# SyncE issues every DMA transpose, and ScalarE's copies in the mixer change their order

### What is the reference?

```python
x = x + 0.5 * rms_norm(swiglu(rms_norm(x, ffn1_pre_g), ffn1_w_in, ffn1_w_out), ffn1_post_g)   # 1024 -> 2*2816 -> 1024
h = rms_norm(x, mix_pre_g)
q, k, v, g_out, f_low, p_in, xq, gates = split(h @ w_in)          # 7184 columns
log_a = log_sigmoid(f_low @ w_fu + b_f) / 16
o  = gla_chunked(q * 128**-0.5, k, v, log_a)                      # state per 64 frames, 4 heads
ya = (rms_norm(o) * silu(g_out)) @ w_up_gla
yb = (multiscale_pool(p_in, w_pool) * pool_scale) @ w_up_pool     # windows 2, 4, 8, 16
yc = memory_cross_attention(xq, rms_norm(mem), w_mem_kv) @ w_up_xattn   # 256 memory tokens, 4 heads
merged = sigmoid(gates[0]) * ya + sigmoid(gates[1]) * yb + sigmoid(gates[2]) * yc
x = x + rms_norm(merged @ w_o, mix_post_g)
x = x + 0.5 * rms_norm(swiglu(rms_norm(x, ffn2_pre_g), ffn2_w_in, ffn2_w_out), ffn2_post_g)
x = rms_norm(x, final_g)
```

### What does the change do?

- DMA transposes are issued by SyncE (turn in sync_program), between its stores of weights, gains and outputs; ScalarE issues none.
- by_dma names more units: the first FFN of units 2 to 7 is now turned by DMA instead of by TensorE.
- In the mixer, TensorE projects one more block of values ahead of the last scores, reads the last block of memory after the keys' transposes, and ScalarE copies value(1, 1) ahead of exps(3) and the first keys, block by block, ahead of attended(3).
- In the first tile, the pool's maps are multiplied into w_up_pool (fold) with the first unit's chunks of groups 4 and 5 instead of the second unit's.
- kept_at: the first group of w1_in is stored at its first use instead of the second; up_gla and its gates at the second use instead of the fourth; the pool's gates at the third use instead of the second.

The diff, cut to its core:

```diff
...
             if name in ("w1_in", "w2_in"):
-                return 1 if c0 % DFF < (12 if name == "w1_in" else 4) * 128 else 0
-            if name == "up_gla" or name == "w_in" and 4112 <= c0 < 5136:
-                return 3
-            if name == "up_xattn" or name == "w_in" and c0 >= 6160:
+                return 1 if (2 if name == "w1_in" else 0) <= c0 % DFF // 128 < (12 if name == "w1_in" else 4) else 0
+            if name == "up_xattn" or name == "w_in" and c0 >= 5136:
                 return 2
-            if name == "w_in" and (c0 >= 5136 or c0 in (1536, 512, 2048, 2560)):
+            if name == "up_gla" or name == "w_in" and (c0 >= 4112 or c0 in (1536, 512, 2048, 2560)):
                 return 1
...
 
-            return stage == "mix" and u != 0 or stage == "ffn2" and u != 1
+            return u >= 2 or (stage, u) in (("mix", 1), ("ffn2", 0))
 
...
             n = u // 2
-            return hT_in[u % 2][b], 16 * (max(2 * n, 1) if stage == "mix" else 2 * n + 1)
+            return hT_in[u % 2][b], 16 * {"ffn1": 3 * n - 1, "mix": max(3 * n, 1), "ffn2": 3 * n + 1}[stage]
 
...
                 sp.dma_start(out=y[n * 128:(n + 1) * 128, :], in_=xres[:, s, :]).then_inc(y_out[s], 16)
+
+            def turn(stage, u, blocks):
+
+                c0 = (u % 2) * U
+                for b in blocks:
+                    sp.wait_ge(dve_done, V["hb", stage, u, b])
+                    sp.dma_start_transpose(out=hT[:, :, c0 + b * 128:c0 + (b + 1) * 128], in_=hbuf[:, b, :]).then_inc(
+                        hT_in[u % 2][b], 16)
 
...
                 first += ffn[0]
+                keep_weights(first)
+                if by_dma("mix", 2 * m):
+                    turn("mix", 2 * m, range(NB))
+                keep_weights(first + 3)
+                load_gain(gain_no(m, "pre2"))
+                turn("mix", 2 * m + 1, (0, 1))
+                keep_weights(first + 4)
+                turn("mix", 2 * m + 1, (2,))
+                keep_weights(first + 5)
+                turn("mix", 2 * m + 1, (3,))
                 keep_weights(first + 12)
-                load_gain(gain_no(m, "pre2"))
                 load_gain(gain_no(m, "post2"))
+                keep_weights(first + 25)
+                turn("ffn2", 2 * m, (0, 1))
+                keep_weights(first + 26)
+                turn("ffn2", 2 * m, (2,))
+                keep_weights(first + 27)
+                turn("ffn2", 2 * m, (3,))
                 first += 44
...
                 load_gain(gain_no(m, "final"))
+                if by_dma("ffn2", 2 * m + 1):
+                    turn("ffn2", 2 * m + 1, range(NB))
                 if m + 1 < ntiles:
                     load_gain(gain_no(m, "pre1_next"))
+                keep_weights(first + 18)
+                if m + 1 < ntiles:
+                    turn("ffn1", 2 * m + 2, range(NB))
                 first += ffn[1]
-                keep_weights(first)
                 for h in range(2):
...
                     if h == 1:
+                        if m + 1 < ntiles:
+                            turn("ffn1", 2 * m + 3, range(NB))
                         keep_weights(first + 4)
...
                             values(6)
-                    if kv and h == 1 and g in (4, 5) and jj in (2, 3):
+                    if kv and h == 0 and g in (4, 5) and jj in (2, 3):
                         slab[0] = ib + 1
...
                     elif b >= 2 and by_dma(st, u1):
-                        pe.wait_ge(dve_done, V["y", "mix", u1, 1, b])
+                        prev = ("mix", u1) if f == 2 else ("ffn2", u1 - 2)
+                        pe.wait_ge(dve_done, V["y", prev[0], prev[1], 1, b])
                     elif b == 2:
...
                 project_t(2, wv, 0, "v", 0, 1)
+                after("v", u, 2, 0)
+                project_t(4, wv, 1, "v", 1, 1)
                 after("v", u, 1, 0)
...
                 scores(3, 1, 0)
-                after("v", u, 2, 0)
-                project_t(4, wv, 1, "v", 1, 1)
                 read_memory(1, 6)
...
                 P["slab used", ik] = P.n
-                read_memory(3, 3)
 
...
                     elif c == 1:
-                        after("kt", u)
+                        after("kt", u, 1)
                     else:
...
                 keys_t(1, 7)
-                after("kt", u)
+                read_memory(3, 3)
+                after("kt", u, 0)
                 update(0)
...
                     act_done, A.tick("hT", stage, u, b))
-
-            def transpose_in(stage, u, b):
-
-                c0 = (u % 2) * U
-                act.wait_ge(dve_done, V["hb", stage, u, b])
-                act.dma_start_transpose(out=hT[:, :, c0 + b * 128:c0 + (b + 1) * 128], in_=hbuf[:, b, :]).then_inc(
-                    hT_in[u % 2][b], 16)
 
...
                         jj = j - groups(f)[g][0]
-                        if h == 1 and g in (4, 5) and jj in (2, 3):
+                        if h == 0 and g in (4, 5) and jj in (2, 3):
                             at = [n for n, slab in enumerate(plan) if slab == ("up_pool", 0, 4, (g - 4) * 512, 512)][0]
...
                     for b in trailing(kv, f, i):
-                        if by_dma(st, u1):
-                            transpose_in(st, u1, b)
-                        else:
+                        if not by_dma(st, u1):
                             evac_hT(st, u1, b, (base + 6 + b % 2) % 8, hT, U)
...
                         for b in (b0, b0 + 1):
-                            if by_dma(nxt, un):
-                                transpose_in(nxt, un, b)
-                            else:
+                            if not by_dma(nxt, un):
                                 evac_hT(nxt, un, b, out_bank(st, 1, b), hT, 0)
...
 
-                def next_hT(b):
-                    transpose_in(nx, un, b)
-
                 def exps(b, b0, b1):
...
                 pooled(2, 3)
-                next_hT(0)
                 exps(1, 6, 7)
...
                 value(1, 0, 0)
-                next_hT(1)
                 exps(2, 5, 3)
...
                 value(0, 1, 2)
-                next_hT(2)
+                value(1, 1, 4)
                 exps(3, 1, 0)
-                value(1, 1, 4)
                 attended(1, 6)
...
                 mult(0)
-                next_hT(3)
                 attended(2, 5)
...
                 mult(3)
+                act.wait_ge(pe_done, P["kt", u, 0])
+                for b in range(2):
+                    act.activation(out=kt[:, b, :], in_=psum16((4 + 5) % 8)[:, b * 512:(b + 1) * 512], func=AF.Copy).then_inc(
+                        act_done, A.tick("kt", u, b))
                 attended(3, 3)
-                act.wait_ge(pe_done, P["kt", u, 0])
-                act.activation(out=kt[:, 0:2, :].rearrange("p b d -> p (b d)"), in_=psum16((4 + 5) % 8), func=AF.Copy).then_inc(
-                    act_done, A.tick("kt", u))
 
```

### What does the profiler show before the change?

The page is one execution under the profiler, slowest core; times in us unless marked ns, Lnnn a source line. Parts: engine busy times, 40 slices in busy tenths (PEclk is TensorE's granted clock), DMA queues, the critical chain, the costliest instruction groups (busy, mean ns, idle before and its releaser), DMA issues.

```text
span 3246.9 us, 46188 instructions; the slowest of 8 cores (3216.4 to 3246.9 us)
## 1 busy us (share of the span) xinstructions
PE 3129.0 (96%) x15656; PEld 1457.3 (45%) x15656; DVE 1366.6 (42%) x1926; ACT 1187.2 (37%) x2371; POOL 465.3 (14%) x537
## 2 busy tenths in 40 slices
PE   6989999999899999999999999999999999999998
PEld 2434444444444444444444444444444444444443
DVE  2214657421421475741152166664133227575313
ACT  4214636321421363631241155553134126373313
POOL 1011414100000040400000022210000003030000
PEclk8999999999999999999999999999999999999999
DMA  9899999977982567583253354444145154434323
GB/s 172 148 174 222 138 203 156 175 165 140 230 218 83 173 142 183 135 201 87 104 162 143 127 156 128 152 124 149 69 157 175 57 176 131 156 117 157 96 85 136
DMA packets 228948, 479.18 MB, mean 148 GB/s; under 512 B 69616, under 2 KB 173680, under 8 KB 196464
## 3 DMA queue, kind: packets, MB, share of 16 engines
q0 software_dynamic: 138448, 355.52, 45.1%
q1 hardware_dynamic: 31136, 106.03, 9.8%
q10 hardware_dynamic: 59136, 14.69, 3.0%
HBM read 480.42 MB, written 72.35 MB: 170 GB/s over the span
## 4 chain that ended last, share of the span: by engine, by line
PE 85%; DMA 7%; ACT 4%; issue 2%; DVE 2%; ACTq 0%; DVEq 0%; SPq 0%; POOL 0%; POOLq 0%
PE ps L496 84%; DMA wring<-ffn_w_out 2%; DMA wring<-ffn_w_in 1%; ACT state L1306 1%; DMA wring<-w_up_gla 1%; DMA wring<-wscr 1%; ACT uT L1209 1%; DMA xres<-x 1%; DMA y<-xres 1%; ACT hbuf L1350 1%; PE ps L509 0%; DMA wscr<-wring 0%; DVE state L1643 0%; DVE uT L1570 0%; ACT state L1024 0%
## 5 line engine op out<-in xcount | busy, mean ns | idle before, releaser
L496 PE MATMUL ps<-hT,wring 128*128 128x512 bf16 x8704 | 1949.1, 380 | 25.3 <-ACT uT L1189 10.6
L496 PEld LDWEIGHTS ps<-hT,wring 128*128 128x128 bf16 x8704 | 846.4, 98 | 1045.3 <-issue 55.6
L496 PE MATMUL ps<-wring,uT 128*128 128x512 bf16 x3328 | 725.3, 380 | 14.4 <-DMA wring<-ffn_w_out 12.8
L1477 DVE TENSOR_TENSOR uT<-satmp,ps 128x512 bf16<-128x512 f32 x352 | 241.5, 687 | 916.0 <-PE ps L496 866.7
L1063 ACT ACTIVATE satmp<-ps 128x512 f32<-128x512 f32 x352 | 209.5, 597 | 867.9 <-PE ps L496 864.1
L496 PEld LDWEIGHTS ps<-wring,uT 128*128 128x128 bf16 x3328 | 325.5, 98 | 408.0 <-issue 19.8
L478 POOL DMA_DIRECT2D wring<-wscr x282 | 157.7, 559 | 1978.2 <-PE ps L496 1854.8
L1392 DVE TENSOR_TENSOR ybuf<-ps,gbuf 128x512 f32<-128x512 f32 x192 | 132.4, 691 | 412.3 <-ACT state L1017 409.2
L1017 ACT ACTIVATE state<-ps 128x512 bf16<-128x512 f32 x192 | 114.7, 597 | 483.1 <-PE ps L496 472.9
L496 PE MATMUL ps<-uT,wring 128*128 128x512 bf16 x1024 | 253.6, 380 | 6.9 <-DMA wring<-w_up_gla 6.8
L1337 ACT ACTIVATE satmp<-ps 128x512 f32<-128x512 f32 x192 | 113.8, 597 | 375.7 <-DVE uT L1676 137.8
(11 more groups left out here) (119 smaller groups left out, 1692.3 us busy)
## 6 DMA issues: line engine op xcount, KB each, us to landing
wring<-wscr POOLq DMA_DIRECT2D x208, 1024.0 KB, 6.1
wscr<-wring SPq DMA_DIRECT2D x44, 1024.0 KB, 10.1
wring<-w_in POOLq DMA_DIRECT2D x30, 1024.0 KB, 15.9
wring<-ffn_w_in POOLq DMA_DIRECT2D x24, 1024.0 KB, 17.7
wring<-wscr POOLq DMA_DIRECT2D x46, 512.0 KB, 5.9
wring<-wscr POOLq DMA_DIRECT2D x28, 768.0 KB, 5.1
xres<-x SPq DMA_DIRECT2D x32, 512.0 KB, 9.5
y<-xres SPq DMA_DIRECT2D x32, 512.0 KB, 6.7
```

Of the source, the lines that this page charges most:

```text
L496: return pe.matmul(out, lhsT=lhsT, rhs=rhs, start=start, stop=stop)
L1477: dve.tensor_tensor(out=uT[:, j, h * U:(h + 1) * U], in0=satmp[:, i % 2, :], in1=psb[(base + 2 * (i % 3) + 1) % 8][:], op=ALU.mult).then_i ...
```

### How long did it take before?

| | before |
|---|---|
| time, median of 3 runs (us) | 3250.36 (3250.35 to 3469.01) |
| the profiled execution's own time (us) | 3248.44 |
| its span, slowest core (us) | 3246.9 (the eight cores: 3216.4 to 3246.9) |
| mean granted TensorE clock, cores | 0.990 to 0.993 |
| PE busy | 3129.0 us, 96% |
| DVE / ACT / POOL busy | 42% / 37% / 14% |
| DMA moved | 479.18 MB, mean 148 GB/s |
| chain that ended last | PE 85%, DMA 7%, ACT 4% |

### What was expected?

TensorE, busy for 96% of the span, was taken to bound the kernel. Its terms, 13 + 15 + 5 + 5 + 4 + 6 - 3 = 45 us, gave about 3205 us, with a range of 3185 to 3240 us.

### What happened to the run time?

The edit hardly moved the run time (+0.45%).

The changed kernel is a little slower: the ratio of its time to the time before is 1.0045, with a 95% interval of 1.0025 to 1.0065, some 15 us of 3250. The plain medians are 3275.07 us (8 runs) against 3251.07 us (8 runs); in some runs of either kernel the cores of a die showed a lower granted clock and a much longer time, and the ratios here leave those out.

What follows compares the result with a forecast made beforehand.

Steps and rivals of the forecast that it cites:

- The wait at the crossing from the first to the second tile: Around the tiles, the 8.0 us of TensorE's transpose behind VectorE's late ybuf can only halve: a gain of 4 us.
- The way to a slower end that I named: At each first FFN and mixer, in-order SyncE holds a transpose behind an unreleased store; 5 us at some 15 places, 3280 us.
- The transposes taken from TensorE: First FFN of units 2 to 7: 192 transposes leave TensorE's queue, a gain of about 13 us.
- The mixer's waits: In the mixers, gains of 15 us (attended copy, ScalarE's transpose issue), 5 us (keys' copy) and 5 us (projections' waits).
- The wait for the attended copy: In eight mixers the last scores wait 18.3 us; a values projection now runs ahead of them, part of the 15 us.
- the keys' copy: In the mixer, this copy, halved and moved ahead, ends most of its 6.5 us wait: a gain of 5 us.
- the evacuations: Projections wait 10.6 us for ScalarE's copies; 5 us taken as gain, since reordering moves part of such waits elsewhere.
- The weight copies: Earlier copies end the second w_up_gla and second tile's ffn_w_in waits: 6 us, against about 3 lost in the first tile.

### Why was the prediction wrong?

I forecast 3205 us, 45 us faster; the kernel became 0.45% slower. **The main cause is four DMA transposes, those of the first FFN's activations of unit 2, at the end of the first tile.** They are issued while the DMA engines are busy, with GpSimd's fills of the weight ring all along and with weight stores at the start, take 35.5 us on SyncE instead of about 5 (four times the median of 1.23 us), and hold back the output stores behind them, so that the x loads, the norm of unit 3 and the eviction for TensorE come some 20 us late. With only these four given back to TensorE and all else as changed, the kernel took 0.9944 of the time before [0.9901, 0.9987], and the stretch from the second to the third mixer fell from 662.5 to 633.4 us (637.1 before).

Point by point:

- **The wait at the crossing from the first to the second tile, TensorE's 8.0 us for VectorE's late eviction, "can only halve" (a gain of 4 us): this step failed.** I saw that the third chunk needs the same eviction, but took the eviction's own time as given. It hangs on a chain of stores and loads that SyncE issues, and the change put transposes ahead of them. The wait rose from 8.0 to 19.9 us in the slowest cores' traces (from 7.5 to 20.4 us in the median of the cores), about half of the 24.6 us by which TensorE's idle time grew from the second mixer to the third; the rest are above all waits for w_up_gla in the second mixer (4.8 us in the median), for transposed activations (up to 6.1 us a core) and for weights read from the copies (up to 5.4 us). TensorE's clock paid as well: from 884 to 904 us, when it idled, the granted clock was 0.55 of full, near the lower of its two levels (1.2 of 2.4 GHz), from 904 to 928 us 0.94, and the 104 matmuls after it took 24.22 us, 0.233 us each, against 88 in 19.16 us, 0.218 each, from 894 us on before, at a granted clock of 1.00; that is 1.6 us more.
- **The way to a slower end that I named, SyncE holding a transpose behind a store, was the right engine with the order reversed.** I priced it at 5 us in 15 places. It was one place, with the stores behind the transposes: the crossing, where the stretch grew by 25 us. No other stretch from one mixer to the next grew by more than 3 us in the median.
- **The transposes taken from TensorE (13 us): right in size.** Where the crossing has no weight stores left, from the sixth to the seventh mixer, the stretch fell by 4.2 us for one tile's 64 transposes (3.7 us of it busy time), a third of 13 us.
- **The mixer's waits (15, 5 and 5 us): the waits named went, the time did not come.** The wait for the attended copy (18.3 us) and for the keys' copy (6.5 us) have no row any more, and that for the evacuations fell from 10.6 to 3.8 us. But waits for the state's copy rose from 1.9 to 19.2 us and those for the transposed probabilities from 0.8 to 11.7 us, so the list of waits gives back 28.2 of the 31.6 us that it lost. Four stretches that run from a tile's first mixer to its second changed by +1.5, -1.0, -0.5 and +2.9 us. The step that failed is taking a wait that goes for time that comes, without asking what the engine behind it waits for next. In the first, second and seventh mixer that was GpSimd, which the prediction left out: ScalarE must have GpSimd's last pooled mean before it goes on to the state's copy, and now waits 6.2, 3.0 and 3.3 us for it; before, on the slowest core, it waited for GpSimd at that place in no mixer. Of the 18.3 us that were to go, 11.2 us lay in the first two of these mixers. In the other five mixers TensorE's waits for ScalarE's copies shrank by 0.4 us at most.
- **The weight copies (6 against 3 us): no gain that can be told.** With the old order of copies put back and the rest kept, the ratio was 1.0039 [1.0020, 1.0059] against 1.0045 [1.0025, 1.0065]. By medians the old order was 4.6 us slower from the fourth to the fifth mixer, but 5.4 us faster in the crossing and 3.7 us faster from the seventh mixer to the eighth; the sum, 4.5 us, is inside the intervals. Of the two waits that were to go, that for w_up_gla in the fourth mixer went (3.4 us on the slowest core before) but in the second mixer, where that copy is now stored, such a wait grew to a median of 4.8 us, against nothing in the median before and at most 0.9 us with the old order; I had set 3 us for more stores in the first tile. The wait for ffn_w_in in the second tile grew from 3.1 to 5.8 us in the slowest cores' traces.

Why the four are slow was narrowed, not settled. It isn't SyncE's queue: issued from ScalarE's queue at nearly the same moment, they took 46.3 us. Nor do weight stores have to be in flight: in the changed kernel the last one had landed at 834.5 us, and the third and fourth transpose, issued at 838.3 and 845.7 us, took 7.3 and 16.3 us; on all eight cores these two were issued with no store in flight and took 5.8 to 21.7 us each. What was in flight all along is GpSimd's fills, about three at a time. With two weight stores issued behind the transposes instead of ahead, the four took 12.4 us and the time was 0.9986 of before [0.9974, 0.9997]; but GpSimd then waited 21.3 us for one of those stores before it could fill the next slot, so that run took away fills as well as stores, and the transposes issued as the fills ran out took 2.7 and 1.2 us. The fills are thus the likelier cause. It stays open, because no run kept the stores and took away the fills alone, and the first two transposes, begun beside stores, were still under way when the last two were issued. How a fill slows a transpose inside the DMA engines no run here shows.

### What carries over to other kernels?

A DMA issued by an in-order engine costs that engine its issue time, and the issue time of a DMA transpose is not a constant: read it in the stretch where it will run, beside the transfers that will be in flight, not as the median of the kernel. Before a transfer is put ahead of others in a queue, follow those behind it to the engine that bounds the kernel; here an output store released an x load, a norm and an eviction. Before a wait is counted as time won, find what the engine behind it waits for next; here it was a fourth engine, GpSimd. The stretch between two fixed matmuls is the measure, not the sum of the waits that vanish. And when an experiment moves a transfer to clear the DMA engines, look at what else it holds back: here a store that moved held a slot of the ring, and with it the fills.

### What did the runs show of the hardware?

- The issue of a DMA transpose of 128 x 1024 bf16 took 1.23 us in the median on the changed kernel's slowest core and up to 16.3 us at the crossing, with ring fills in flight and no store; the four there landed 26.2 to 32.2 us after issue, against 3.4 us in the median. The Trainium skill (DMA: Bandwidth & Descriptors, "Issuing engines are not separate DMA queues") calls the time that it takes to initiate a DMA usually small beside the DMA itself; here the issue of one took 16.3 us of the 27.8 us to its landing, and the measurement decides.
- Issuing from ScalarE's queue instead of SyncE's did not help: 46.3 us for the four, against 35.5 us, at nearly the same point of the program.
- With two weight stores of 1.0 and 0.75 MB moved behind the transposes the four took 12.4 us and not 35.5; no fill of the ring was issued then for 21.8 us, because the slots that the two stores read were not yet free.
